# Forget-gate logits in the sparse projection, forgetting attention under its chunks

## The diff under test

The loads, all four engines' programs and the places of the tiles change. The chunk for the logits alone is gone: the weights' 8 logit columns and the 3480 sparse columns, which lie side by side, are loaded as one run of 3488 columns in seven chunks, the last 416 wide. The four late transposes move into the first of these chunks. The forgetting attention is cut into steps, one after each half of chunks 1 to 6 (48 steps, number g): the gates' arithmetic at g = 2 to 6, head u's scores on TensorE after g = 5 + 4u, its transposes 4 halves later and its values 7 halves later, with VectorE's and ScalarE's steps at lags 3, 4, 5, 7 and 10. Scores now have one PSUM buffer (`sc` 0) and values one (`sc` 1) for all heads. The squares of one more sparse head (9 instead of 10 done early) move from the chunks into the compression stage behind them. Tiles move in SBUF so that both stages' data fit together.

```diff
+FOX_FIRST, FOX_STEP = 5, 4
...
-        fox = place("fox", [P, NT, 3 * FOX_W], F32, 28)
...
-        nsa = place("nsa", [P, NT, NSA_W], F32, 16)
...
+        fox = place("fox", [P, NT, 3 * FOX_W], F32, 16)
...
+        pf = [place(f"pf{b}", [P, CAUSAL], F32, 16 + 1.5 * b) for b in range(2)]
+        pfT = [place(f"pfT{b}", [P, CAUSAL], F32, 19 + 1.5 * b) for b in range(2)]
+        unread = place("unread", [P, 4, QH], F32, 28)
...
+        wide = place("logits_and_nsa", [P, NT, HEADS + NSA_W], F32, 56.75)
+        nsa = wide[:, :, HEADS:HEADS + NSA_W]
+        kp = [place(f"kp{n}", [P, CMP * ROWS + 98], F32R, 16 + 4.25 * n) for n in range(4)]
...
+        def fox_unit(g, lag):
+
+            u, rest = divmod(g - FOX_FIRST - lag, FOX_STEP)
+            return u if rest == 0 and 0 <= u < HEADS else None
...
             w2 = A["w_in_2"][0]
-            weights(w2, 7, KD, uniform=6, widths={6: HEADS})
-            weights(w2, 7, KD, col0=NSA0, uniform=6, widths={6: NSA_W - 6 * CW})
+            weights(w2, 6, KD)
+            weights(w2, 7, KD, col0=F_LOGIT0, uniform=6, widths={6: HEADS + NSA_W - 6 * CW})
...
+            weights(6, KD, fox_drain, uniform=4, during={4: square_part, 5: during_v}, first=first_fox, leave_last=True)
+            use += 16
+            probs_use = use
+
+            def fox_part(g):
+
+                if g == 3:
+                    act.wait_ge(S("flog_abs"), 1)
+                    link(nc.scalar.activation(logf[:, 2, :], logf[:, 1, :], ACT.Exp, scale=-1.0))
+                    nc.scalar.activation(logf[:, 3, :], logf[:, 2, :], ACT.Ln, bias=1.0).then_inc(S("flog_ln"), 1)
+                u = fox_unit(g, 4)
+                if u is not None:
+                    act.wait_ge(S("fox_max"), u + 1)
+                    for t, (lo, hi) in enumerate(((0, P), (P, CAUSAL))):
+                        k = 24 + 2 * u + t
+                        last = nc.scalar.activation(pf[u % 2][:, lo:hi], pf[u % 2][:, lo:hi], ACT.Exp,
+                                                    bias=mxs[:, k:k + 1], accum_out=sums[:, k:k + 1])
+                    last.then_inc(S("fox_exp"), 1)
+                u = fox_unit(g, 7)
+                if u is not None:
+                    bank, free = tp_wait(act, At(probs_use + u))
+                    if u >= 2:
+                        act.wait_ge(S("fox_pv"), u - 1)
+                    nc.scalar.activation(pfT[u % 2][:], bank[:, 0:CAUSAL], ACT.Copy).then_inc(free, 1)
...
-            causal("fox", HEADS, pf, pfT, 0)
...
-            early_heads = [(t, head) for head in range(10) for t in range(NT)]
+            early_heads = [(t, head) for head in range(9) for t in range(NT)]
...
-            nsa_out = copy_out(nsa, KD, {6: NSA_W - 6 * CW}, rstd=stat[:, 14:15])
-            weights(7, KD, nsa_out, uniform=4, widths={6: NSA_W - 6 * CW}, leave_last=True,
-                    during={5: heads_squared, 6: raw_keys})
+            w6 = {6: HEADS + NSA_W - 6 * CW}
+            nsa_out = copy_out(wide, KD, w6, rstd=stat[:, 14:15])
+
+            def during_nsa(c):
+
+                def after(j):
+                    fox_part(8 * (c - 1) + j)
+                    if c == 5:
+                        heads_squared(j)
+                    elif c == 6:
+                        raw_keys(j)
+                return after
+
+            use += 8
+            weights(7, KD, nsa_out, uniform=0, widths=w6, leave_last=True,
+                    first=lambda j: fox_out(At(5)) if j == 1 else None,
+                    during={0: during_logits, **{c: during_nsa(c) for c in range(1, 7)}})
...
-                        squares([(t, head) for head in (10, 11) for t in range(NT)])
+                        for heads in ((9, 10), (11,)):
+                            squares([(t, head) for head in heads for t in range(NT)],
+                                    [sc[b % 2][:, b // 2 * QH:(b // 2 + 1) * QH] for b in range(4)])
...
+            weights(6, KD, fox_out, uniform=4, during={1: finish_x3, 4: head_sums, 5: during_v}, first=first_fox,
+                    leave_last=True)
+            use += 24
+            logits_acc = n.acc
+
+            def log_gates(g):
+
+                if g == 2:
+                    dve.wait_ge(acc_free[logits_acc % 2], 2 * (logits_acc // 2) + 2)
+                    fb = fbias[:].unsqueeze(1).to_broadcast([P, NT, HEADS])
+                    link(V.tensor_tensor(flog[:], wide[:, :, 0:HEADS], fb, ALU.add))
+                    fl = flog[:].rearrange("p t h -> p (t h)")
+                    link(V.tensor_scalar(logf[:, 0, :], fl, 0.0, None, ALU.min))
+                    V.scalar_tensor_tensor(logf[:, 1, :], fl, -1.0, fl, ALU.mult, ALU.max).then_inc(S("flog_abs"), 1)
+                elif g == 4:
+                    dve.wait_ge(S("flog_ln"), 1)
+                    link(V.tensor_tensor(logf[:, 0, :], logf[:, 0, :], logf[:, 3, :], ALU.subtract))
+                    link(V.tensor_scalar(logf[:, 1, :], logf[:, 0, :], -1.0, None, ALU.mult))
+                    dve.sem_inc(S("logf_made"), 1)
+                elif g == 6:
+                    dve.wait_ge(S("cum_made"), 1)
+                    link(V.tensor_copy(ctok[:].rearrange("p t h -> p (t h)"), sc[0][:, 0:16]))
+                    dve.sem_inc(S("ctok_made"), 1)
+                    dve.wait_ge(S("masks_made"), 1)
+
+            def fox_part(g):
+
+                log_gates(g)
+                u = fox_unit(g, 3)
+                if u is not None:
+                    dve.wait_ge(S("fox_scores"), u + 1)
+                    if u >= 2:
+                        dve.wait_ge(S("fox_turned"), u - 1)
+                    for t, (lo, hi) in enumerate(((0, P), (P, CAUSAL))):
+                        last = V.scalar_tensor_tensor(pf[u % 2][:, lo:hi], sc[0][:, lo:hi], ctok[:, t, u:u + 1],
+                                                      cmask[:, lo:hi], ALU.add, ALU.add)
+                    link(last)
+                    for t, (lo, hi) in enumerate(((0, P), (P, CAUSAL))):
+                        k = 24 + 2 * u + t
+                        last = V.tensor_reduce(mxs[:, k:k + 1], pf[u % 2][:, lo:hi], AX, ALU.max, negate=True)
+                    last.then_inc(S("fox_max"), 1)
+                u = fox_unit(g, 5)
+                if u is not None:
+                    dve.wait_ge(S("fox_exp"), u + 1)
+                    r = rcp[:, 48 + 2 * u:50 + 2 * u]
+                    link(V.reciprocal(r, sums[:, 24 + 2 * u:26 + 2 * u]))
+                    for t, (lo, hi) in enumerate(((0, P), (P, CAUSAL))):
+                        last = V.tensor_scalar(pf[u % 2][:, lo:hi], pf[u % 2][:, lo:hi], r[:, t:t + 1], None, ALU.mult)
+                    last.then_inc(S("fox_probs"), 1)
+                u = fox_unit(g, 10)
+                if u is not None:
+                    dve.wait_ge(S("fox_pv"), u + 1)
+                    V.tensor_copy(oT[:, u, :], sc[1][:, 0:T]).then_inc(S("fox_o"), 1)
...
-            causal("fox", HEADS, pf, 0, fox_bias, lambda u, r: None, 0, 1)
...
-            weights(7, KD, h_hi, h_lo, uniform=4, widths={6: HEADS},
-                    first=turned_x("x_gained", use),
-                    during={5: turn_early, 6: turn_late})
-            use += 8
-            pe.wait_ge(S("logf_made"), 1)
-
-            lf = logf[:, 0, :]
-            MM(sc[0][:, 0:HEADS], upper[:], lf[:, 0:HEADS], start=True, stop=True)
-            MM(sc[0][:, HEADS:2 * HEADS], ones[:], lf[:, 0:HEADS], start=True, stop=False)
-            MM(sc[0][:, HEADS:2 * HEADS], upper[:], lf[:, HEADS:2 * HEADS], start=False, stop=True).then_inc(
-                S("cum_made"), 1)
-            use += 8
-            for b in range(2):
-                pe.wait_ge(tp_free[b], uses_before(use, b))
-            pe.wait_ge(S("ctok_made"), 1)
+            weights(6, KD, h_hi, h_lo, uniform=4, first=turned_x("x_gained", use), during={5: turn_early})
+            use += 16
+            probs_use = use
...
             def fox_values(h, pT):
-                if h >= 2:
-                    pe.wait_ge(S("fox_o"), h - 1)
                 v = 2 * FOX_W + h * P
-                MM(sc[h % 2][:, 0:T], fox[:, 0, v:v + P], pT[:, 0:T], start=True, stop=False)
-                return MM(sc[h % 2][:, P:T], fox[:, 1, v:v + P], pT[:, T:CAUSAL], start=False, stop=True)
-
-            causal("fox", HEADS, pf, pfT, fox_scores, fox_values)
-            pe.wait_ge(S("fox_o"), HEADS)
+                MM(sc[1][:, 0:T], fox[:, 0, v:v + P], pT[:, 0:T], start=True, stop=False)
+                return MM(sc[1][:, P:T], fox[:, 1, v:v + P], pT[:, T:CAUSAL], start=False, stop=True)
+
+            def fox_part(g):
+
+                if g == 3:
+                    pe.wait_ge(S("logf_made"), 1)
+                    lf = logf[:, 0, :]
+                    MM(sc[0][:, 0:HEADS], upper[:], lf[:, 0:HEADS], start=True, stop=True)
+                    MM(sc[0][:, HEADS:2 * HEADS], ones[:], lf[:, 0:HEADS], start=True, stop=False)
```

(130 more changed lines are left out.)

2 lines of the change are left out of this document (removed).

## The computation

```
xn = _rms(x, norm_attn[l])
(fq, fk, fv, f_logit, nq, kc, vc, ksl, vsl, kw, vw,
 nsa_gate, gate_a, gate_b) = jnp.split(xn @ w_in[l], points, axis=-1)
fq = _rms(fq.reshape(B, T, FOX_HEADS, FOX_HEAD_DIM), fox_q_gain[l])
fk = _rms(fk.reshape(B, T, FOX_HEADS, FOX_HEAD_DIM), fox_k_gain[l])
log_f = jax.nn.log_sigmoid(f_logit + fox_f_bias[l])
c = jnp.cumsum(log_f, axis=1).transpose(0, 2, 1)
s = einsum('bhqd,bhkd->bhqk', q, k) * scale
s = s + c[..., :, None] - c[:, :, None, :]
o_a = einsum('bhqk,bhkd->bhqd', _masked_softmax(s, causal), v)
```

## The kernel as it stood

| | |
|---|---|
| median of 3 executions | 2902.28 us (2896.66 to 2905.79) |
| profiled execution | 2895.28 us, its span 2893.3 us |
| TensorE (PE) busy | 2681.9 us, 93% of the span |
| VectorE (DVE) busy | 1657.4 us, 57% |
| ScalarE (ACT) busy | 1200.2 us, 41% |
| chain that ended last | PE 88%, DVE 8%; the weight products alone (`acc` L417) 80% |
| granted TensorE clock, mean | 0.97 |

### Its profile

One profiled execution on the slowest core, in us unless ns is written; L12 is line 12 of the kernel. 1 busy time (PEld: TensorE's weight loads), 2 busy tenths in 40 slices (PEclk: granted clock), 3 DMA queues, 4 the chain that ended last, 5 costly groups with the idle time before them and its releaser, 6 DMA issues.

```text
span 2893.3 us, 31590 instructions
## 1 busy us (share of the span) xinstructions
PE 2681.9 (93%) x12207; PEld 2211.4 (76%) x12207; DVE 1657.4 (57%) x1809; ACT 1200.2 (41%) x1583; POOL 9.5 (0%) x62
## 2 busy tenths in 40 slices
PE   0499678899999999999989989999999999999999
PEld 0388556778888888888878876888888888888887
DVE  6767778667554555555544655554555554545454
ACT  1244334444443444444434543444445444334443
POOL 0000000000000000000000000000000000000000
PEclk9999789899999999999989978999999999999999
DMA  8788457757655555555325530656555555565654
GB/s 337 295 276 271 152 209 253 254 205 279 229 191 202 189 188 201 192 186 186 124 102 189 170 124 5 206 182 198 185 183 190 189 188 191 191 199 177 200 189 145
DMA packets 256913, 566.00 MB, mean 196 GB/s; under 512 B 12071, under 2 KB 27172, under 8 KB 244260
## 3 DMA queue, kind: packets, MB, share of 16 engines
q1 hardware_dynamic: 254276, 562.87, 57.4%
q10 hardware_dynamic: 2530, 1.65, 0.2%
HBM read 562.39 MB, written 2.10 MB: 195 GB/s over the span
## 4 chain that ended last, share of the span: by engine, by line
PE 88%; DVE 8%; ACT 1%; issue 1%; DMA 1%; ACTq 1%; DVEq 0%
PE acc L417 80%; DVE acc_ada L1353 3%; PE tp L431 3%; PE acc L2581 1%; DVE w_lo L370 1%; DMA w_raw<-in_w_ada_dram 1%; PE acc L2652 0%; DMA perow<-in_cmp_pe_v_dram 0%; PE acc L2651 0%; PE tp L2256 0%; ACT w_hi L365 0%; ACTq L643 0%; DVE mxs L1597 0%; DVE mxs L1884 0%; PE sc L2664 0%
## 5 line engine op out<-in xcount | busy, mean ns | idle before, releaser
L370 DVE TENSOR_TENSOR w_lo<-w_raw,w_hi 128x1024 fp32r<-128x1024 f32 (+1 forms) x890 | 1055.0, 1207 | 615.6 <-ACT w_hi L365 609.7
L365 ACT ACTIVATE w_hi<-w_raw 128x1024 fp32r<-128x1024 f32 (+1 forms) x890 | 916.7, 1047 | 905.9 <-PE acc L417 855.0
L417 PE MATMUL acc<-w_hi,h_hi 128*128 128x512 f32 (+2 forms) x2304 | 712.1, 390 | 17.6 <-DVE h_lo L1424 11.1
L417 PE MATMUL acc<-w_lo,h_hi 128*128 128x512 f32 (+2 forms) x2304 | 706.9, 388 | 0.0
L417 PE MATMUL acc<-w_hi,h_lo 128*128 128x512 f32 (+2 forms) x2304 | 706.3, 388 | 0.0
L417 PEld LDWEIGHTS acc<-w_hi,h_hi 128*128 128x128 f32 x2304 | 430.8, 190 | 104.3 <-DVE h_lo L1424 12.4
L417 PEld LDWEIGHTS acc<-w_lo,h_hi 128*128 128x128 f32 x2304 | 435.4, 190 | 87.4
L417 PEld LDWEIGHTS acc<-w_hi,h_lo 128*128 128x128 f32 x2304 | 435.1, 190 | 87.3
L417 PE MATMUL acc<-w_hi,f_hi 128*128 128x512 f32 x864 | 268.6, 392 | 0.0
L417 PE MATMUL acc<-w_lo,f_hi 128*128 128x512 f32 x864 | 266.2, 389 | 0.0
L417 PE MATMUL acc<-w_hi,f_lo 128*128 128x512 f32 x864 | 266.1, 389 | 0.0
(11 more groups left out here) (391 smaller groups left out, 1736.3 us busy)
## 6 DMA issues: line engine op xcount, KB each, us to landing
w_raw<-in_w_ff_dram SPq DMA_DIRECT2D x128, 1024.0 KB, 5.4
w_raw<-in_w_in_dram SPq DMA_DIRECT2D x108, 1024.0 KB, 5.0
w_raw<-in_w_ada_dram SPq DMA_DIRECT2D x96, 1024.0 KB, 5.2
w_raw<-in_w_ffn_gate_dram SPq DMA_DIRECT2D x44, 1024.0 KB, 5.1
w_raw<-in_w_ffn_up_dram SPq DMA_DIRECT2D x44, 1024.0 KB, 5.1
w_raw<-in_w_ffn_down_dram SPq DMA_DIRECT2D x44, 1024.0 KB, 5.0
w_raw<-in_w_out_dram SPq DMA_DIRECT2D x32, 1024.0 KB, 5.0
w_raw<-in_w_up_fox_dram SPq DMA_DIRECT2D x8, 1024.0 KB, 5.1
```

The source lines that it names most:

```text
L365: nc.scalar.activation(dst, src, ACT.Copy).then_inc(hi_done, 1)
L370: nc.vector.tensor_tensor(dst, src, hi.bitcast(F32), ALU.subtract).then_inc(lo_done, 1)
L417: last = nc.tensor.matmul(acc[b][:, t, 0:width], st[:, kt, t * P:(t + 1) * P], w[:, slot, kt - 2 * j, 0:width], start=(kt == 0 and n == 0) ...
```

## Expected

TensorE was taken to bound the kernel, falling off only between the two projections: 59.3 - 22.0 - 3.3 = 34 us saved, less 2 us for waits, gates and squares, so 32 us and 2870 us, range 2863 to 2880.

## Timing with the edit

Run time went down by 1.4%.

The changed kernel took 2861.72 us (median of 4 executions, 2855.52 to 2862.66); the kernel before took 2901.03 us (4 executions, 2896.66 to 2905.79) beside it. The ratio is 0.986, with a 95% interval of 0.9838 to 0.9881: it is 39.3 us faster. In the profiled executions the span went from 2893.3 to 2853.8 us.

What follows compares the result with a forecast made beforehand.

Steps and rivals of the forecast that it cites:

- the mechanism given: Between the two projections: logit chunk, gates wait, slow attention start and end, and weights wait go away; 32 us saved.
- That all of the gap lies on the path: Between the two projections: the 59.3 us, less the last transposes, all lie on the path.
- TensorE's own work, 22 us for eight heads: Forgetting attention: a steady head takes 3.10 us, 0.35 of it idle; eight heads at 2.75 us stay, 22 us.
- Four transposes moved out of the thin chunk, the gates' cumulative sum and eight more columns, 3.3 us: Sparse chunks: late transposes at about 0.5 us each, cumulative sum and eight last-chunk columns add about 3.3 us, an estimate.
- The 2 us taken off for waits, first gates and moved squares: ScalarE's tight chunk (16.74 of 23 us busy), first gates, squares moved into compression: 2 us less saved.
- The way to end slower, waits of a half at each step of a head: In-order programs bind: each head's three TensorE steps wait about 2.7 us; all 24 cost 65 us, about 2935; slower 0.03.

## Review

### Why the time fell outside the range, and what the prediction mis-sized

The forecast was 2870 us, within 2863 to 2880, with 0.94 for faster by over 0.3%. The kernel was faster by the mechanism given, and took 2861.72 us, 1.3 us below the range: the gain was 39.3 us where 32 had been forecast. The step that failed is the sizing of what stays on TensorE's path: TensorE's added work was put at 25.3 us (22.0 + 3.3) and came to 23.1, and 2 us were taken off for waits that did not occur. That is 4.2 us of the missing 7.3; the other 3.1 have no cause that the runs show.

**The main cause.** TensorE sets this stage's pace, and between the two projections of the second block it spent 59.3 us on what takes it 23 us of its own work under the chunks: a chunk of products 8 columns wide, most of it at half clock, a wait for the gates, an attention whose heads waited for the other engines, and a restart. The change took away the stops. The stage, from the first drain of the q chunk to the transposes in the last sparse chunk, went from 310.9 to 274.9 us, 36.0 less: 11.7 us of TensorE's idle time went, all of it, and 24.3 us of its busy time, while the granted clock rose from 0.95 to 1.00. With the logits joined but the attention by itself the kernel took 2879.35 us, 17.6 more than the changed kernel (17.3 in the stage); with the attention under the chunks but the thin chunk kept it took 2885.72 us, 24.0 more (23.0 in the stage). Against the kernel before in their own series these two gained 19.7 and 13.3 us, so each part pays alone.

**That all of the gap lies on the path:** right. Nothing of it was given back behind the stage: from there to the split of the heads' outputs, compression and sparse attention, it took 161.3 us (161.4 before).

**TensorE's own work, 22 us for eight heads:** mis-sized. The prediction took a head's period in the steady middle (3.10 us) less the idle time in the record (0.35). That idle time counts from the modelled end of the last product, but the records of products overlap: pairs start 0.22 us apart and each pair is shown as 0.39. The true idle time in a period was about 0.52 us, by the starts. Under the chunks a head takes 2.54 us by the starts, 20.3 for eight. With the attention left out the stage was 20.5 us shorter. This is 1.7 us of the miss (22.0 - 20.3).

**Four transposes moved out of the thin chunk, the gates' cumulative sum and eight more columns, 3.3 us:** mis-sized by 0.5. They come to 1.9 + 0.6 + 0.3 = 2.8 us; the last is an estimate.

**The 2 us taken off for waits, first gates and moved squares:** the term that was furthest off. They did not occur; TensorE had no wait in the stage. The tight chunk has ScalarE busy for 17.58 of 24 us, and the first gates, with two table loads, came in time. With these sizes the sum is 59.3 - 20.3 - 2.8 = 36.2 us, against 36.0 measured.

**The rest, some 3 us, is not explained by the program.** With the terms right the forecast would have been 2866 us, inside the range. The measured ratio's interval, 0.9838 to 0.9881, is a gain of 34.5 to 47.0 us and holds 36. In the profiled pair, whose spans differ by 39.5 us, the first block, which is the same program, ended 3.4 us earlier in the changed kernel; in two kernels made from the changed one it ended as late as before. In another series the kernel before had a median of 2899.0 us over 17 executions, 2.0 less than beside the changed kernel. That the time fell just outside the range is in part chance: the range was laid from 2902.28 us, and the kernel before then took 2901.03 us, 1.25 us less, against a miss of 1.28. A lower end that allowed for such spread would have held.

**The way to end slower, waits of a half at each step of a head:** it did not happen, and why was shown. When maximum and exponential were put in the same step as the scores, and the later steps of a head one or two halves behind, TensorE met 24 waits for split weights, 75.1 us, and the kernel took 2977.87 us (one execution, 2898.59 for the kernel before beside it). The lags are what makes the overlap free. ScalarE and VectorE split weights up to four halves ahead of TensorE, as far as the ring allows. If a step on them needs TensorE's result of the same half, that lead is gone, although both are idle for about half of the time (in the changed kernel's stage VectorE is busy for 155.9 of 274.9 us, ScalarE for 131.5). The forecast had put this rival at 2935 us: it counted 24 waits as 65 us, where they took 75.1, and left out the half clock behind the longer ones, about 30 us.

**On the clock.** The granted clock fell from 1.00 to 0.50 (1.2 GHz) in the thin chunk, although TensorE was shown as busy without a gap. Windows of the kernel before (PE busy, PEld busy, ..., granted clock):

```profile
1443.00:1444.00 1.00, 1.00 (x11) 1.00 (x10) 0.00 (x0) 0.89 (x3) 0.00 (x0) 1.00 0.70 117
1445.00:1446.00 1.00, 1.00 (x6) 1.00 (x7) 0.66 (x3) 0.00 (x0) 0.00 (x0) 0.50 1.05 410
1496.00:1498.00 2.00, 2.00 (x7) 1.68 (x7) 0.42 (x1) 1.85 (x3) 0.00 (x0) 0.50 0.00 0
```

The first two windows lie in the thin chunk, the third in the attention's end. The clock came back at about 1472 us, within the attention, and fell once more for the last heads' values, behind a wait of 1.90 us. The Trainium skill, page "TensorE: Matmul & The Clock Gate", section "What's actually happening", says that the clock gate lets pulses through according to how busy the array has been lately. The half clock behind the wait of 4.3 us for the gates, measured with the logits joined and the attention by itself, agrees with that; why it fell in the thin chunk, no run here shows.

### What to carry to other kernels

A small serial stage between two long dense ones costs more than its own time: the drain, the half clock and the restart belong to it (here 59.3 us for 23 us of TensorE's work), so it is worth cutting it into steps and putting them between the halves of the dense stage. Give each step a lag near the lead that the supplying engines have over the one that sets the pace: with lags of 3 to 10 halves, behind a ring of 4, there was no wait, and the same steps with lags of 0 to 2 cost 116 us more; lags between the two were not tried. A thin remainder of a projection (here 8 columns, 20 us) should be joined to its neighbour where the columns lie side by side; that alone gained 19.7 us here.

### What the runs showed of the hardware

- A product of 8 columns, with its own weights to load, took as long as one of 128. Pairs of such products started 0.22 us apart at full clock, as pairs of the scores' 128-column products do, and 0.43 at half clock (1444.76 to 1445.19 us before), so 110 and 213 ns each, against 227 ns for one of 512 columns at full clock. The weight loads (PEld) were shown as busy for all of 1441 to 1447 us, so the load is the likely limit; no run varied it. The spacing of 110 ns agrees at full clock, though each load is shown as 192 ns, as the records overlap; at half clock the spacing is twice that, and the measurement decides.
- Behind the wait of 4.3 us for the gates the scores ran at half clock: 3.12 us for the first head instead of 1.55. A wait of 1.90 us ahead of the last heads' transposes was followed by half clock in the kernel before (granted clock 0.50 from 1496 to 1498 us) and by full clock with the logits joined and the attention by itself (1.00 from 1494 to 1500.6 us). Behind the wait of 1.74 us for fresh weights both ran at full clock.
- The same kernel's compression and sparse attention took 161.4 us from the end of the changed stage on in one execution and 170.9 in another, with the median of its value products at 382 and 634 ns and a granted clock of 0.82 and 0.76. Differences of some 10 us between single executions need no cause in the program.
